# A quarter of the first norm's shift: TensorE multiplies its slab instead of VectorE's running sums

## The chip, the core and the metric

One core of a Trainium2 chip runs the whole program in one launch. The metric is the device time of an execution in microseconds (us). TensorE (PE) multiplies into PSUM, VectorE (DVE) and ScalarE (ACT) do the elementwise work, GpSimd (POOL) and SyncE (SP) issue most of the loads.

## The reference, cut to what matters

The reference is a stack of transformer blocks on 512 tokens of 1024 features (`x`), with a context of 256 tokens (`ctx`). The first thing it computes is a normalised and modulated input, for the tokens with the condition `c` and for the context with `c_ctx`:

```
params(cond) = silu(cond) @ ada_w[0] + ada_b[0]       # 6 x 1024: shift, scale, ...
ax = rms_norm(x,   norm_mix[0]) * (1 + scale(c))     + shift(c)
ac = rms_norm(ctx, norm_mix[0]) * (1 + scale(c_ctx)) + shift(c_ctx)
qx, kx, vx, gx = split(ax @ w_qkvg);  kc, vc = split(ac @ w_qkvg[:, D:4*D])
```

The shift is the first 1024 columns of `silu(cond) @ ada_w[0]`, the scale the next 1024. Everything behind it (retention, a convolution mixer, feed-forward layers, a second block) hangs on `ax` and `ac`.

## The kernel before, in words

Activations are held feature-major: feature tile k (0 to 7) has 128 features on the partitions and the tokens along the row. Weights come in 1 MB slabs of 128 x 2048 floats. Each slab is split in a rounded high part, made by ScalarE (`round_slab`, `w_hi`, L1174), and a rest, made by VectorE (`rest_slab`, `w_lo`, L1697), and each product is three matmuls (high by high, rest by high, high by rest, L529 to L531). The normalised activations are split in the same way.

The order on each engine is the order in which the code stands; engines meet at semaphores. In the start of the program this is what happens.

- SP issues all loads into one queue (L470 to L486): parameter vectors, conditions, `x`, four scale slabs (`early_raw`), four shift slabs (`shift_slab`: two in `ada_raw`, one in `rg`, one in `pre_rows`), the first weight slab, the context (`xc`, which lies in `rs`), the second weight slab, tables.
- The scale is made by TensorE. `scale_part(a)` (L587) multiplies the two silu columns (`silu_c`, stationary, 2 columns) by a scale slab as moving operand, 8 matmuls of 256 columns. ScalarE copies the two rows out (`scale_copy`, L1245, into `normed`), TensorE turns them into columns (L603), and VectorE adds the bias and makes the gains (L1812 to L1756).
- The shift is made by VectorE. `shift_pass(a, j)` (L1782) runs over a 128 x 2048 slab whose rows are features: two SCALAR_TENSOR_TENSOR of 128 x 1024, each with a running sum that gives one column of 128 features. j is 0 for `c`, 1 for `c_ctx`. Quarter a of the shift gives the tiles 2a and 2a+1. `shift_bias` (L1796) adds the bias.
- `norm_tail("mix0", ...)` (L1700) makes the eight tiles of `ax`: for each k VectorE writes `normed` (L1718), ScalarE adds the shift and rounds (`act_hi`, L1226), VectorE makes the rest (`act_lo`, L1710). `normed` has two buffers. Ahead of k = 2, 4 and 6 it calls `last_shifts`, which before this change made quarter 2 ahead of tile 2 and quarter 3 ahead of tile 4. ScalarE rounds the second weight slab between its tiles 3 and 4 (the `mid` of `shifted`, L1222).
- Behind it VectorE makes `w_lo` of the second slab, the context's shift quarters 2 and 3, and then the context's norm tail, eight tiles of 256 tokens (`ctx_hi`, `ctx_lo`).
- TensorE follows: a sum of the context's squares (L573), the first weight slab's two tiles in step with `act_lo` (`tile_pair`), the second slab's two tiles over `ax` (48 matmuls of 512 columns), and then the same slab over the context (48 matmuls of 256 columns), for which it waits until all of `ctx_lo` is there (`pe.wait_ge(lo_ready, 2 * KT)`). From there on the heads of the retention run.

Of the kernel before, what the change touches and what calls it, by code (L numbers as in the profile page):

```python
# [21 lines left out]
P = 128  # L22
D = 1024
KT = D // P
# [56 lines left out]
VEC = {}  # L81
# [11 lines left out]
ALU = mybir.AluOpType  # L93
ACT = mybir.ActivationFunctionType
# [3 lines left out]
def build(nc, slabs, ada, c_row, x_in, ctx_in, vecs, decay, rope1, consts, positions, per_head, out):  # L98
# [6 lines left out]
    with ExitStack() as ctx:  # L105
# [7 lines left out]
        PS = ctx.enter_context(nc.psum_tensor("PS", [P, 8, 512], F32))  # L113
        vec = sb("vec", [P, N_VEC])
        silu_c = sb("silu_c", [P, KT, 2])
        mod = sb("mod", [P, 2 * 6 * KT])
        mod_ctx = sb("mod_ctx", [P, 2 * KT])
# [18 lines left out]
        acc = sb("acc", [P, D])  # L136
# [3 lines left out]
        with ExitStack() as own:  # L140
# [13 lines left out]
            with ExitStack() as ret:  # L154
                with ExitStack() as passing:
                    spare = sb("spare", [P, 2, D], F32, passing)
                ctx_hi = sb("ctx_hi", [P, KT, C], F32R, ret)
                with ExitStack() as passing:
                    ctx_sq = sb("ctx_sq", [P, KT, C], F32, passing)
                ctx_lo = sb("ctx_lo", [P, KT, C], F32R, ret)  # L160
                with ExitStack() as gates:
                    rg = sb("rg", [P, RVT, T], F32, gates)
                rq_hi = sb("rq_hi", [P, RDT, T], F32R, ret)
                rk_hi = sb("rk_hi", [P, RDT, T + C], F32R, ret)
                rs_hi = sb("rs_hi", [P, KEYT, T], F32R, ret)
                with ExitStack() as scores:
                    rs = sb("rs", [P, KEYT, T], F32, scores)
                rs_lo = sb("rs_lo", [P, KEYT, T], F32R, ret)
                with ExitStack() as rows:
                    pre_rows = sb("pre_rows", [P, 3, D], F32, rows)  # L170
                rv_hi = sb("rv_hi", [P, KEYT, RV], F32R, ret)
                rv_lo_x = sb("rv_lo_x", [P, TT, RV], F32R, ret)
                toep = sb("toep", [P, TOEP_X + TOEP_C], F32, ret)
                rope = sb("rope", [P, 2 * (T // GRID_W + GRID_W)], F32, ret)


                rq_lo = (rs_lo[:, 5, :], rs_hi[:, 5, :])
                rk_lo_x = (rs_lo[:, 4, :], rs_hi[:, 4, :])
                rv_lo = [rv_lo_x[:, t, :] for t in range(TT)] + [rv_lo_c[:, t, :] for t in range(CT)]
                ry_hi, ry_lo = rv_hi[:, 0:RVT, :], rv_lo_x[:, 0:RVT, :]  # L180
                shift_slab = [ada_raw[:, 0, :], ada_raw[:, 1, :], rg[:, :, :].rearrange("p a b -> p (a b)"),
                              pre_rows[:, 0:2, :].rearrange("p a b -> p (a b)")]
                ctx_row = pre_rows[:, 2, :]
                scale_rows = normed[0:2, :, :]
                std_c, rstd_c = rs[:, 4, 0:C], rs[:, 5, 0:C]
                xc = rs[:, 0:4, :].rearrange("p a b -> p (a b)").rearrange("p (k t) -> p k t", k=KT)
            with ExitStack() as ffn:
# [267 lines left out]
        @block.sync  # L455
        def _(sp):
            def load(n, j):
                sp.dma_start(raw[:, j, :], slabs[bass.ds(n, 1)].rearrange("o p n -> p (o n)")).then_inc(slab_landed[j], 16)

            def scale_load(a):  # L460
                sp.dma_start(early_raw[:, a, :], ada[4 + a]).then_inc(scale_landed[a], 16)

            def shift_load(a):
                sp.dma_start(shift_slab[a], ada[a]).then_inc(shift_landed[a], 16)

            def x_load(half):
                k = half * (KT // 2)
                sp.dma_start(x[:, k:k + KT // 2, :], x_in[:, k:k + KT // 2, :]).then_inc(x_landed[half], 16)

            sp.dma_start(vec[:, :], vecs).then_inc(vec_landed, 16)  # L470
            scale_load(0)
            sp.dma_start(silu_row[:, :], c_row[0]).then_inc(row_landed, 16)
            sp.dma_start(ctx_row, c_row[1]).then_inc(row_landed, 16)
            x_load(0)
            shift_load(0)
            x_load(1)
            scale_load(1)
            sp.dma_start(early_raw[:, 2:4, :], ada[6:8].rearrange("a p n -> p a n")).then_inc(scale_landed[2], 16)
            shift_load(1)
            load(0, 0)  # L480
            sp.dma_start(xc, ctx_in).then_inc(xc_landed, 16)
            shift_load(2)
            shift_load(3)
            load(1, 1)
            sp.dma_start(rope[:, :], rope1).then_inc(tables_landed, 16)
            sp.dma_start(toep[:, :], decay[0]).then_inc(tables_landed, 16)  # L486
            with sp.Fori(0, n_slabs // 2 - 1) as i:
                for j in range(2):

                    sp.wait_ge(w_lo_done, i * 2 + (j + 1))  # L490
                    load(i * 2 + (2 + j), j)
            if n_slabs % 2:
                sp.wait_ge(w_lo_done, n_slabs - 2)
                load(n_slabs - 1, (n_slabs - 1) % 2)

            for k in range(2, KT + 1, 2):
                sp.wait_ge(x_final, k)
                sp.dma_start(out[:, k - 2:k, :], x[:, k - 2:k, :]).then_inc(out_stored, 16)
            sp.wait_ge(out_stored, 16 * (KT // 2))
# [26 lines left out]
        def _(pe):  # L526
# [55 lines left out]

            pe.wait_ge(consts_set, 2)

            def scale_part(a):

                pe.wait_ge(scale_landed[min(a, 2)], 16)  # L587
                b, at = divmod(a * 256, T)
                for k in range(KT):
                    mm = pe.matmul(PS[0:2, b, at:at + 256], silu_c[:, k, :], early_raw[:, a, k * 256:(k + 1) * 256],  # L590
                                   start=(k == 0), stop=(k == KT - 1))
                mm.then_inc(early_summed, 1)

            pe.wait_ge(silu_c_done, 2)
            scale_part(0)
            norm_sum(nth("mix0"))
            for a in range(1, 4):
                scale_part(a)
            pe.wait_ge(vec_landed, 16)
            for b in range(2):  # L600
                pe.wait_ge(early_copied, b + 1)
                for m in range(4 * b, 4 * b + 4):
                    mm = pe.transpose(PS[:, 3, 2 * m:2 * m + 2], scale_rows[:, b, (m % 4) * P:(m % 4 + 1) * P],  # L603
                                      vec[0:2, VEC["unit"]:VEC["unit"] + 2])
            mm.then_inc(pre_summed, 1)
            context_sum(nth("ctx"))

# [561 lines left out]
        def _(act):  # L1169

            def round_slab(n, i=0, step=2):

                act.wait_ge(slab_landed[n % 2], i * (step * 8) + 16 * (n // 2 + 1))
                act.activation(w_hi[:, n % 2, :], raw[:, n % 2, :], ACT.Copy).then_inc(w_hi_done, 1)  # L1174
# [69 lines left out]
            def scale_copy(b):  # L1244

                act.wait_ge(early_summed, 2 * b + 2)
                act.activation(scale_rows[:, b, :], PS[0:2, b, :], ACT.Copy).then_inc(early_copied, 1)

            scale_copy(0)
            round_slab(0)  # L1250
            act.wait_ge(xc_landed, 16)
            for k in range(KT):
                if k == KT // 2:
                    scale_copy(1)
                act.activation(ctx_sq[:, k, :], xc[:, k, :], ACT.Square).then_inc(sq_ready, 1)
            act.wait_ge(gain_done, 3)
            shifted(0, lambda k: mod[:, k:k + 1], lambda k: act_hi[:, k, :], T, lambda: round_slab(1))
# [422 lines left out]
        def _(dve):  # L1680
            links = [0]

            def link(ins):

                links[0] += 1
                ins.then_inc(vchain, 1)
                dve.wait_ge(vchain, links[0])
# [106 lines left out]

            def shift_bias(sums, m0, m1):

                dve.wait_ge(pre_step, m1)
                dve.wait_ge(vchain, links[0])
                link(dve.tensor_tensor(sums[:, m0:m1], sums[:, m0:m1], vec[:, m0:m1], ALU.add))

# [7 lines left out]
            shift_bias(mod, 0, 4)  # L1808
            rest_slab(0, 0)
            dve.wait_ge(pre_summed, 1)  # L1810
            scales = PS[:, 3, 0:2 * KT].rearrange("p (m two) -> p m two", two=2)
            dve.tensor_tensor(mod[:, KT:2 * KT], scales[:, :, 0], vec[:, KT:2 * KT], ALU.add).then_inc(vchain, 1)  # L1812
            links[0] += 1
            link(dve.tensor_tensor(mod_ctx[:, KT:2 * KT], scales[:, :, 1], vec[:, KT:2 * KT], ALU.add))
            make_gain(0, VEC["norm_mix"], mod_ctx[:, KT:2 * KT])
            make_gain(1, VEC["norm_mix"], mod[:, KT:2 * KT])
            dve.sem_inc(gain_done, 1)
# [3 lines left out]

            def last_shifts(k):

                if k < 6:
                    shift_pass(k // 2 + 1, 0)
                    shift_bias(mod, k + 2, k + 4)

            norm_tail("mix0", lambda k: x[:, k, :], g(1), lambda k: mod[:, k:k + 1],
                      lambda k: act_hi[:, k, :], lambda k: act_lo[:, k, :], T, rstd, last_shifts)
            rest_slab(1, 1)  # L1830
            shift_pass(2, 1)
            shift_pass(3, 1)
            shift_bias(mod_ctx, 0, 8)
            dve.sem_inc(ada_used, 2)
            dve.wait_ge(std_ready, 2)
            link(dve.reciprocal(rstd_c, std_c))
# [875 lines left out]
```

## Time and profile before

| | us |
|---|---|
| median of 3 runs (lowest, highest) | 2232.42 (2231.70, 2233.12) |
| the profiled execution's own time | 2231.61 |
| its span in the trace | 2229.9 |
| PE busy in the span | 2153.0 (97%) |
| DVE busy | 1182.5 (53%) |
| ACT busy | 750.0 (34%) |
| granted PE clock, mean | 0.99 |

PE is busy nearly all through, except in the first fortieth of the span (55.7 us), where it is busy 7 tenths, and in the last. The change lies in that first fortieth. The chain of waits gives 86% of the span to PE, 8% to DVE, 3% to ACT.

### The profile page before, as it was taken

What the parts mean: (1) busy time and instruction counts of PE and PEld (TensorE: products, weight loads), DVE (VectorE), ACT (ScalarE), POOL (GpSimd) and SP (SyncE); (2) the same over time, 40 slices, a digit from 0 to 9 for tenths busy, and PEclk for the clock granted to TensorE, in tenths of its full rate; (3) what the DMA queues carried; (4) which work ended last, traced back from release to release, by engine and by line L of the source; (5) the groups of instructions that cost most, each with busy time, mean ns of one, the idle gap of its engine ahead of it and who ended that gap; (6) DMA issues with size and microseconds to landing.
All of it is one profiled execution on the core that took longest, in us unless ns stands there. A gap on an engine that the chain in (4) does not pass through costs nothing.

```text
span 2229.9 us, 25930 instructions
## 1 busy us (share of the span) xinstructions
PE 2153.0 (97%) x9962; PEld 1756.1 (79%) x9962; DVE 1182.5 (53%) x1548; ACT 750.0 (34%) x1005; POOL 25.1 (1%) x52
## 2 busy tenths in 40 slices
PE   7999999999999999999999999999999998999996
PEld 4888888888788888788888888888568876888885
DVE  6665646456876333545662233367777457422424
ACT  4332322323422122332332222245665524313321
POOL 0000000000000000000000000000000000000000
PEclk9999999999999999999999999999999999999998
DMA  7242323314377222222222222232110011222220
GB/s 307 107 147 75 134 87 111 111 57 147 134 282 280 95 94 94 95 94 94 95 94 94 95 95 94 94 111 86 47 39 21 20 57 57 94 101 91 104 99 38
DMA packets 33026, 232.48 MB, mean 104 GB/s; under 512 B 3776, under 2 KB 4032, under 8 KB 5696
## 3 DMA queue, kind: packets, MB, share of 16 engines
q1 hardware_dynamic: 26192, 185.56, 23.5%
q0 software_dynamic: 5760, 41.95, 5.0%
q10 hardware_dynamic: 1008, 4.07, 0.5%
q8 instruction: 45, 0.74, 0.1%
q14 instruction: 21, 0.17, 0.0%
HBM read 229.46 MB, written 2.10 MB: 104 GB/s over the span
## 4 chain that ended last, share of the span: by engine, by line
PE 86%; DVE 8%; ACT 3%; issue 2%; DMA 1%; SPq 0%; DVEq 0%; ACTq 0%
PE PS L529 27%; PE PS L530 27%; PE PS L531 27%; DVE normed L1718 1%; DMA ada_raw<-ada 1%; PE PS L1038 1%; PE PS L1048 1%; DVE act_lo L1710 1%; DVE w_lo L1697 1%; PE PS L562 1%; ACT w_hi L1174 0%; DVE act_lo L1727 0%; DVE rstd L1706 0%; PE PS L883 0%; DVE rstd L2156 0%
## 5 line engine op out<-in xcount | busy, mean ns | idle before, releaser
L1697 DVE TENSOR_TENSOR w_lo<-raw,w_hi 128x2048 fp32r<-128x2048 f32 x162 | 371.0, 2290 | 546.1 <-ACT w_hi L1174 546.1
L529 PE MATMUL PS<-act_hi,w_hi 128*128 128x512 f32 x1584 | 624.6, 394 | 23.7 <-DVE act_lo L1727 10.7
L1174 ACT ACTIVATE w_hi<-raw 128x2048 fp32r<-128x2048 f32 x162 | 310.2, 1915 | 983.4 <-PE PS L531 979.7
L530 PE MATMUL PS<-act_lo,w_hi 128*128 128x512 f32 x1584 | 619.9, 391 | 0.0
L531 PE MATMUL PS<-act_hi,w_lo 128*128 128x512 f32 x1584 | 619.5, 391 | 0.0
L529 PEld LDWEIGHTS PS<-act_hi,w_hi 128*128 128x128 f32 x1584 | 299.1, 189 | 93.8 <-issue 16.0
L531 PEld LDWEIGHTS PS<-act_hi,w_lo 128*128 128x128 f32 x1584 | 299.4, 189 | 63.0
L530 PEld LDWEIGHTS PS<-act_lo,w_hi 128*128 128x128 f32 x1584 | 299.4, 189 | 61.8 <-issue 1.0
L529 PE MATMUL PS<-hid_hi,w_hi 128*128 128x512 f32 (+1 forms) x672 | 262.1, 390 | 1.0 <-ACT sg L1658 0.9
L530 PE MATMUL PS<-hid_lo,w_hi 128*128 128x512 f32 (+1 forms) x672 | 261.4, 389 | 0.0
L531 PE MATMUL PS<-hid_hi,w_lo 128*128 128x512 f32 (+1 forms) x672 | 261.4, 389 | 0.0
L529 PEld LDWEIGHTS PS<-hid_hi,w_hi 128*128 128x128 f32 x672 | 126.1, 188 | 28.3 <-ACT sg L1658 1.8
L530 PEld LDWEIGHTS PS<-hid_lo,w_hi 128*128 128x128 f32 x672 | 126.1, 188 | 26.2 <-issue 0.2
L531 PEld LDWEIGHTS PS<-hid_hi,w_lo 128*128 128x128 f32 x672 | 126.1, 188 | 26.2
L1766 DVE SCALAR_TENSOR_TENSOR ada_raw<-ada_raw,silu_row 128x1024 f32<-128x1024 f32 x80 | 94.7, 1221 | 17.8 <-DMA ada_raw<-ada 14.0
L2013 DVE TENSOR_TENSOR hraw<-sg,PS 128x512 f32<-128x512 f32 x40 | 25.7, 684 | 108.0 <-PE PS L531 108.0
L2499 DVE TENSOR_TENSOR hraw<-sg 128x512 f32<-128x512 f32 x32 | 20.7, 688 | 94.1 <-ACT sg L1658 94.1
L529 PE MATMUL PS<-w_hi,act_hi 128*128 128x512 f32 x128 | 49.8, 389 | 0.0
L530 PE MATMUL PS<-w_lo,act_hi 128*128 128x512 f32 x128 | 49.8, 389 | 0.0
L531 PE MATMUL PS<-w_hi,act_lo 128*128 128x512 f32 x128 | 49.8, 389 | 0.0
L529 PE MATMUL PS<-rv_hi,w_hi 128*128 128x512 f32 x128 | 49.8, 389 | 0.0
L530 PE MATMUL PS<-rv_lo_x,w_hi 128*128 128x512 f32 x128 | 49.8, 389 | 0.0
(424 smaller groups left out, 2465.8 us busy)
## 6 DMA issues: line engine op xcount, KB each, us to landing
raw<-slabs SPq DMA_DIRECT2D x162, 1024.0 KB, 4.8
ada_raw<-ada POOLq DMA_DIRECT2D x40, 1024.0 KB, 5.0
toep<-decay ACTq DMA_DIRECT2D x4, 768.0 KB, 4.4
early_raw<-ada SPq DMA_DIRECT2D x2, 1024.0 KB, 9.5
x<-x_t SPq DMA_DIRECT2D x2, 1024.0 KB, 10.3
ada_raw<-ada SPq DMA_DIRECT2D x2, 1024.0 KB, 15.4
early_raw<-ada SPq DMA_DIRECT2D x1, 2048.0 KB, 18.6
out_t<-x SPq DMA_DIRECT2D x4, 512.0 KB, 2.6
```

The source lines that it names most:

```text
L529: pe.matmul(o, w[0], a[0], start=first, stop=False)
L530: pe.matmul(o, w[0], a[1], start=False, stop=False)
L531: return pe.matmul(o, w[1], a[0], start=False, stop=last)
L562: pe.matmul(PS[:, b, :], ones[:, :], part, start=(k == 5), stop=(k == 7)).then_inc(sq_used, 1)
L1038: mm = pe.matmul(PS[:, g % 2, hs(h)], lv[:, g % 2, hs(h)], gx[:, c, hs(h)], start=True, stop=True)
L1048: mm = pe.matmul(PS[:, 4 + g % 2, hs(h)], gp[:, c, hs(h)], gy[:, c, hs(h)], start=True, stop=True)
L1174: act.activation(w_hi[:, n % 2, :], raw[:, n % 2, :], ACT.Copy).then_inc(w_hi_done, 1)
L1697: dve.tensor_tensor(w_lo[:, k % 2, :], raw[:, k % 2, :], w_hi[:, k % 2, :].bitcast(F32), ALU.subtract).then_inc(w_lo_done, 1)
L1710: dve.scalar_tensor_tensor(out=lo(k), in0=normed[:, k % 2, 0:width], scalar=shift(k), in1=hi(k).bitcast(F32), op0=ALU.add, op1=ALU.subtrac ...
L1718: dve.scalar_tensor_tensor(out=normed[:, k % 2, 0:width], in0=src(k), scalar=g(k), in1=inverse[:, 0:width], op0=ALU.mult, op1=ALU.mult).th ...
L1766: dve.scalar_tensor_tensor(out=w, in0=w, scalar=1.0, in1=silu_row[:, :], op0=ALU.mult, op1=ALU.mult, accum_out=mod[:, bass.ds(i * KT + (2 ...
L2013: dve.tensor_tensor(hraw[:, m, :], sg[:, m, :], bank(2 + m), ALU.mult).then_inc(hraw_ready, 1)
```

## The change

The host lays out the last quarter of the first shift by columns, as it does for the scale. TensorE multiplies it as it does the scale slabs (`by_slab`), into a third bank. ScalarE copies its two rows of 256 into `acc`. TensorE turns them in two more transposes. VectorE adds the bias to both conditions' tiles 6 and 7 with two more small additions. VectorE's running sums over that slab, for `c` and for `c_ctx`, are gone. Its load stands ahead of the context's load. On ScalarE, `scale_copy(1)` no longer stands between the fourth and fifth of the context's squares but ahead of all of them, with the new copy behind it.

```
@@ SP
             load(0, 0)
+            shift_load(3)
             sp.dma_start(xc, ctx_in).then_inc(xc_landed, 16)
             shift_load(2)
-            shift_load(3)
@@ TensorE
+            def by_slab(o, slab):
+                for k in range(KT):
+                    mm = pe.matmul(o, silu_c[:, k, :], slab[:, k * 256:(k + 1) * 256], start=(k == 0), stop=(k == KT - 1))
+                mm.then_inc(early_summed, 1)
...
             for a in range(1, 4):
                 scale_part(a)
+            pe.wait_ge(shift_landed[3], 16)
+            by_slab(PS[0:2, 2, 0:256], shift_slab[3])
...
+            pe.wait_ge(early_copied, 3)
+            for m in range(2):
+                mm = pe.transpose(PS[:, 3, 2 * (KT + m):2 * (KT + m) + 2], shift_row[:, m * P:(m + 1) * P],
+                                  vec[0:2, VEC["unit"]:VEC["unit"] + 2])
             mm.then_inc(pre_summed, 1)
@@ ScalarE
             round_slab(0)
+            scale_copy(1)
+            act.wait_ge(early_summed, 5)
+            act.activation(shift_row, PS[0:2, 2, 0:256], ACT.Copy).then_inc(early_copied, 1)
             act.wait_ge(xc_landed, 16)
             for k in range(KT):
-                if k == KT // 2:
-                    scale_copy(1)
@@ VectorE
-            scales = PS[:, 3, 0:2 * KT].rearrange("p (m two) -> p m two", two=2)
-            dve.tensor_tensor(mod[:, KT:2 * KT], scales[:, :, 0], vec[:, KT:2 * KT], ALU.add).then_inc(vchain, 1)
-            links[0] += 1
-            link(dve.tensor_tensor(mod_ctx[:, KT:2 * KT], scales[:, :, 1], vec[:, KT:2 * KT], ALU.add))
+            turned = PS[:, 3, 0:2 * KT + 4].rearrange("p (m two) -> p m two", two=2)
+            for j, sums in enumerate((mod, mod_ctx)):
+                for m0, m1, at in ((KT, 2 * KT, 0), (6, KT, KT)):
+                    dve.tensor_tensor(sums[:, m0:m1], turned[:, at:at + m1 - m0, j], vec[:, m0:m1], ALU.add).then_inc(vchain, 1)
+                    links[0] += 1
+            dve.wait_ge(vchain, links[0])
...
             def last_shifts(k):
-                if k < 6:
-                    shift_pass(k // 2 + 1, 0)
-                    shift_bias(mod, k + 2, k + 4)
+                if k == 2:
+                    shift_pass(2, 0)
+                    shift_bias(mod, 4, 6)
...
             rest_slab(1, 1)
             shift_pass(2, 1)
-            shift_pass(3, 1)
-            shift_bias(mod_ctx, 0, 8)
+            shift_bias(mod_ctx, 0, 6)
```

ScalarE between the rounding of the first slab and the first tile of `act_hi`. Before:

```order
L1174 ACTIVATE w_hi<-raw 128x2048 [waits slab_landed0]
L1255 ACTIVATE ctx_sq<-rs 128x256 [waits xc_landed]
L1255 ACTIVATE ctx_sq<-rs 128x256 x3
L1247 ACTIVATE normed<-PS 2x512 [waits early_summed]
L1255 ACTIVATE ctx_sq<-rs 128x256 x4
L1226 ACTIVATE act_hi<-normed,mod 128x512 [waits y_ready,gain_done]
```

The same place after (`acc<-PS 2x256` is the copy of the new shift rows):

```order
L1184 ACTIVATE w_hi<-raw 128x2048 [waits slab_landed0]
L1257 ACTIVATE normed<-PS 2x512 [waits early_summed]
L1263 ACTIVATE acc<-PS 2x256 [waits early_summed]
L1266 ACTIVATE ctx_sq<-rs 128x256 [waits xc_landed]
L1266 ACTIVATE ctx_sq<-rs 128x256 x7
L1236 ACTIVATE act_hi<-normed,mod 128x512 [waits y_ready,gain_done]
```

All eight squares of the context now stand behind the new copy.

VectorE in the norm tail of the tokens, from tile 3 to tile 5. Before:

```order
L1718 SCALAR_TENSOR_TENSOR normed<-x,gain,rstd 128x512 [waits lo_ready]
L1710 SCALAR_TENSOR_TENSOR act_lo<-normed,mod,act_hi 128x512 [waits hi_ready]
L1790 SCALAR_TENSOR_TENSOR spare,mod<-pre_rows,silu_row 128x1024 [waits pre_step,shift_landed3,silu_c_done]
L1790 SCALAR_TENSOR_TENSOR spare,mod<-pre_rows,silu_row 128x1024 [waits pre_step]
L1799 TENSOR_TENSOR mod<-mod,vec 128x2 [waits vchain,pre_step]
L1718 SCALAR_TENSOR_TENSOR normed<-x,gain,rstd 128x512 [waits lo_ready,vchain]
L1710 SCALAR_TENSOR_TENSOR act_lo<-normed,mod,act_hi 128x512 [waits hi_ready]
L1718 SCALAR_TENSOR_TENSOR normed<-x,gain,rstd 128x512 [waits lo_ready]
```

The same place after:

```order
L1729 SCALAR_TENSOR_TENSOR normed<-x,gain,rstd 128x512 [waits lo_ready]
L1721 SCALAR_TENSOR_TENSOR act_lo<-normed,mod,act_hi 128x512 [waits hi_ready]
L1729 SCALAR_TENSOR_TENSOR normed<-x,gain,rstd 128x512 [waits lo_ready]
L1721 SCALAR_TENSOR_TENSOR act_lo<-normed,mod,act_hi 128x512 [waits hi_ready]
L1729 SCALAR_TENSOR_TENSOR normed<-x,gain,rstd 128x512 [waits lo_ready]
```

The running sums over the last quarter and their bias no longer stand between two tiles.

VectorE between the rest of the second slab and the context's norm tail. Before:

```order
L1697 TENSOR_TENSOR w_lo<-raw,w_hi 128x2048 [waits w_hi_done]
L1790 SCALAR_TENSOR_TENSOR rg,mod_ctx<-rg,pre_rows 128x1024 [waits pre_step,shift_landed2,silu_c_done]
L1790 SCALAR_TENSOR_TENSOR rg,mod_ctx<-rg,pre_rows 128x1024 [waits pre_step]
L1790 SCALAR_TENSOR_TENSOR pre_rows,mod_ctx<-pre_rows 128x1024 [waits pre_step,shift_landed3,silu_c_done]
L1790 SCALAR_TENSOR_TENSOR pre_rows,mod_ctx<-pre_rows 128x1024 [waits pre_step]
L1799 TENSOR_TENSOR mod_ctx<-mod_ctx,vec 128x8 [waits vchain,pre_step]
L1836 RECIPROCAL rs<-rs 128x256 [waits vchain,std_ready]
```

The same place after:

```order
L1708 TENSOR_TENSOR w_lo<-raw,w_hi 128x2048 [waits w_hi_done]
L1801 SCALAR_TENSOR_TENSOR rg,mod_ctx<-rg,pre_rows 128x1024 [waits pre_step,shift_landed2,silu_c_done]
L1801 SCALAR_TENSOR_TENSOR rg,mod_ctx<-rg,pre_rows 128x1024 [waits pre_step]
L1810 TENSOR_TENSOR mod_ctx<-mod_ctx,vec 128x6 [waits vchain,pre_step]
L1848 RECIPROCAL rs<-rs 128x256 [waits vchain,std_ready]
```

Two running sums are gone here too.

## Rows read from the trace of the kernel before

**Rows 1.** The page, its head.

```profile
span 2229.9 us, 25930 instructions
```

**Rows 2.** The chain that ended last, 0 to 120 us: start us, us, what.

```profile
5.41 20.54 DMA ada_raw<-ada
...
31.11 2.29 DVE w_lo L1697
...
41.72 2.30 DVE spare L1790 x4
...
55.37 2.30 DVE pre_rows L1790 x4
```

**Rows 3.** Timeline, PE: start, us, engine, line, op, out<-in, count, idle before.

```profile
20.60 10.52 PE L590 MATMUL PS<-early_raw,silu_c 128*2 128x256 f32 x48
...
32.73 0.40 PE L603 MATMUL PS<-vec,normed 2*128 2x2 f32 x4 [1.28 <-ACT normed L1247]
33.06 3.72 PE L573 MATMUL PS<-ctx_sq,ones 128*128 128x256 f32 x16
...
54.27 0.39 PE L529 MATMUL PS<-act_hi,w_hi 128*128 128x512 f32 x1
...
64.92 0.39 PE L531 MATMUL PS<-act_hi,w_lo 128*128 128x512 f32 x1
67.72 0.36 PE L529 MATMUL PS<-ctx_hi,w_hi 128*128 128x256 f32 x1 [2.42 <-DVE ctx_lo L1710]
```

**Rows 4.** Timeline, ACT.

```profile
24.25 0.59 ACT L1247 ACTIVATE normed<-PS 2x512 f32<-2x512 f32 x1 [2.76 <-PE PS L590]
...
30.87 1.33 ACT L1255 ACTIVATE ctx_sq<-rs 128x256 f32<-128x256 f32 x4 [0.54 <-DMA rs<-ctx_t]
32.11 0.57 ACT L1247 ACTIVATE normed<-PS 2x512 f32<-2x512 f32 x1
...
34.83 1.33 ACT L1226 ACTIVATE act_hi<-normed,mod 128x512 fp32r<-128x512 f32 x2 [0.93 <-DVE normed L1718]
...
41.09 0.73 ACT L1226 ACTIVATE act_hi<-normed,mod 128x512 fp32r<-128x512 f32 x1 [0.73 <-DVE normed L1718]
41.72 1.90 ACT L1174 ACTIVATE w_hi<-raw 128x2048 fp32r<-128x2048 f32 x1
```

**Rows 5.** Timeline, DVE.

```profile
33.32 0.15 DVE L1812 TENSOR_TENSOR mod<-PS,vec 128x8 f32<-128x8 f32 x1
33.39 0.15 DVE L1814 TENSOR_TENSOR mod_ctx<-PS,vec 128x8 f32<-128x8 f32 x1
...
33.98 1.42 DVE L1718 SCALAR_TENSOR_TENSOR normed<-x,gain,rstd 128x512 f32<-128x512 f32 x2 [0.16 <-DVE gain L1756]
...
44.24 0.75 DVE L1718 SCALAR_TENSOR_TENSOR normed<-x,gain,rstd 128x512 f32<-128x512 f32 x1
44.91 0.75 DVE L1710 SCALAR_TENSOR_TENSOR act_lo<-normed,mod,act_hi 128x512 fp32r<-128x512 f32 x1
...
50.80 2.28 DVE L1697 TENSOR_TENSOR w_lo<-raw,w_hi 128x2048 fp32r<-128x2048 f32 x1
...
70.32 2.29 DVE L1697 TENSOR_TENSOR w_lo<-raw,w_hi 128x2048 fp32r<-128x2048 f32 x1 [2.74 <-ACT w_hi L1174]
```

**Rows 6.** Timeline, SP: the issue of two loads.

```profile
6.41 0.47 SPq L481 DMA_DIRECT2D rs<-ctx_t  x1
6.91 1.97 SPq L464 DMA_DIRECT2D rg<-ada  x1
```

**Rows 7.** DMA issues, 0 to 60 us: KB each, median us to landing.

```profile
rs<-ctx_t SPq DMA_DIRECT2D x1, 1024.0 KB, 24.4
rg<-ada SPq DMA_DIRECT2D x1, 1024.0 KB, 26.4
```

**Rows 8.** Stretches, PE alone: length, busy us (count), granted clock, DMA share, GB/s.

```profile
45.00:50.00 5.00, 4.29 (x12) 0.66 0.00 0
...
67.70:73.50 5.80, 5.78 (x48) 1.00 0.01 3
```

More of the change, by code:

```diff
@@ L184, in build @@
                 scale_rows = normed[0:2, :, :]
+                shift_row = acc[0:2, 0:256]
                 std_c, rstd_c = rs[:, 4, 0:C], rs[:, 5, 0:C]
@@ L588, in scale_part @@
                 b, at = divmod(a * 256, T)
[L589 to L592, printed above, removed]
+                by_slab(PS[0:2, b, at:at + 256], early_raw[:, a, :])
             pe.wait_ge(silu_c_done, 2)
@@ L1795, in shift_bias @@
             def shift_bias(sums, m0, m1):
-                dve.wait_ge(pre_step, m1)
+                dve.wait_ge(pre_step, min(m1, 6))
                 dve.wait_ge(vchain, links[0])
@@ L2690 @@
         "slabs": slab_stream(a),
-        "ada": np.stack([(by_columns if l == 0 and u == 1 else by_features)(a["ada_w"][l][:, u * D:(u + 1) * D], r * 256)
+        "ada": np.stack([(by_columns if l == 0 and (u == 1 or u == 0 and r == 3) else by_features)(a["ada_w"][l][:, u * D:(u + 1) * D], r * 256)
                          for l in range(2) for u in range(6) for r in range(4)]),
```

## The prediction

> **What bounds the kernel now.** I read the page first, then the chain of waits of the first 120 us, then the timelines of PE, ACT and DVE there, then the landing of the loads. The page says that PE is busy 97% of a span of 2229.9 us [rows 1], so a change of the start can only pay where PE waits in the start. The chain shows who makes it wait: from the landing of a shift slab at 5.41 + 20.54 = 25.95 us the chain lies on DVE, and both pieces that the change takes away stand in it, 2.30 us of running sums for the tokens at 41.72 and 2.30 us for the context at 55.37 [rows 2]. The chain meets PE at 67.72 us: PE had finished the second slab's tiles over the tokens (last matmul at 64.92) and then sat 2.42 us until the last `ctx_lo` was there [rows 3]. This is the gate that counts. Behind it PE runs from one stage into the next. So the change is worth what it moves `ctx_lo` ahead, and at most the 2.42 us of that wait, unless PE's own work ahead of the gate moves too.
>
> **The change part by part.** I follow one instant, the start of the context's matmuls on PE (67.72).
>
> *The load.* The context's load landed at 6.41 + 24.4 = 30.8 us, the next of the same size at 6.91 + 26.4 = 33.3 [rows 6, 7]. The moved shift slab takes the first place, the context the second. TensorE reaches the new matmuls at 20.60 plus three parts. 48 records take 10.52 us with the tail of the last, 16 of them 3.45 us from start to start (47 starts to 30.74) [rows 3], so at about 30.95. The slab is there just then: I add nothing, and if it is late, its lateness adds in full. The load of quarter 2 moves one place back, to 33.3 plus the 2.5 us between two landings, 35.8; DVE wants it at about 38.9, so it is covered.
>
> *TensorE's new work.* One part of 16 records: 3.45 us. The copy of part 1 began 3.65 us after that part's first matmul (24.25 against 20.60) [rows 3, 4], so the new copy begins at 30.95 + 3.65 = 34.6. The copy of 2x512 took 0.57 to 0.59 us, a pass over 128x256 about 0.4 [rows 4]; I take 0.4 for 2x256, so it ends at 35.0. TensorE meanwhile makes the eight old transposes (8 by about 0.085, from 32.73 to 33.06 for four [rows 3]) from 34.4 to 35.05, and then two more, to about 35.3. The trace before does not show what passes from the last transpose to DVE, since DVE was then busy with `w_lo` until 31.11 + 2.29 = 33.40 [rows 2] and had its columns waiting. I take 0.1 us (PE started 0.05 us after a copy of ACT's had ended, 32.11 + 0.57 against 32.73 [rows 3, 4]). So DVE begins its additions at 35.4 instead of 33.32 [rows 5], 2.1 us later, and the two additional ones cost one spacing each, 33.32 to 33.39 [rows 5], 0.15 together. The first `normed` comes at 33.98 + 2.25 = 36.2.
>
> *ScalarE's squares.* They stand behind the new copy now. Four take 1.24 us from start to start (30.87 to 32.11), so eight starting at 34.9 free ACT at 37.4. The first `act_hi` would be due 0.85 us after `normed` (34.83 against 33.98), at 37.1. [rows 4, 5] So ACT decides by 0.3, and the first tile is at 37.4 against 34.83: **+2.6 us**. Its sides: +2.25 if the squares don't bind, +3.3 if copy, transposes and hand-over each take 0.2 to 0.3 more than I took.
>
> *What the tokens' tail loses.* Two running sums and a bias between tile 3 and tile 4: 41.72 to 44.24 [rows 2, 5], **-2.5 us**. But they covered something: ACT's `w_hi` of the second slab, 1.90 us from 41.72 to 43.62, stood beside them [rows 4]. Now tile 4's `act_hi` queues behind it. Counted from the third tile's `act_hi` (41.09): `normed` of tile 4 could start at 41.75 and its `act_hi` at 42.5, but ACT is free at 43.5; it ends at 44.25, and `act_lo` of tile 4, which would be due at 43.85 (two DVE passes behind, by the step of 0.67 between 44.24 and 44.91 [rows 5]), starts at 44.3. **+0.45 us**. Bounds: nothing if DVE's two-buffer lead absorbs it, 1.9 if all of the rounding shows. So `w_lo` of the second slab starts at 50.80 + 2.6 - 2.5 + 0.45 = 51.35 instead of 50.80 [rows 5].
>
> *What the context loses.* Two running sums ahead of its tail: **-2.3 us** [rows 2]. ACT waits idle for this tail, so nothing was covered by them.
>
> *Sum at the gate.* 2.6 - 2.5 + 0.45 - 2.3 = **-1.75 us**: the last `ctx_lo` reaches PE at 65.95 instead of 67.72. Is PE ready then? Its 48 matmuls over the second slab run from 54.27 to 64.92 + 0.23 = 65.15, 10.9 us [rows 3]. They now start when `w_lo` is done, 51.35 + 2.28 = 53.65, not when `tile_pair` ends (the last `act_lo` is there at about 51.4, and its six matmuls take 1.4 us). So they end at 64.55, and 1.4 us of the wait remain. PE's context sum (3.72 us [rows 3]) moves from 33.06 to 35.3 and ends at 39.0, just as the first `act_lo` appears (38.9): nothing.
>
> *Behind the gate.* PE does 5.8 us over the context [rows 8], to 73.5, and wants the third slab, whose `w_lo` ended at 70.32 + 2.29 = 72.6 [rows 5]. That rest follows ACT's rounding, which follows the last `ctx_hi`, so both move together and the 0.9 us stay. I know of nothing behind that is tied to an absolute time: the slabs are loaded when `w_lo` frees a buffer. The gain should arrive at the end whole.
>
> Against the profiled execution: 2231.61 - 1.75 = 2229.86. That execution lay 0.8 us below the median of the runs, so for a median I take 2232.42 - 1.75 = **2230.7 us**.
>
> **The clock as a second opinion.** Between 45 and 50 us the granted clock was 0.66 [rows 8]. With levels of 1 and one half that is 3.4 us at 1.2 GHz, which cost 1.7 us of PE's work. It came after two waits of PE of over 2 us each between the first tiles. Now only one such wait is left (ahead of tile 1), the other went with the running sums. The Trainium skill (TensorE: Matmul & The Clock Gate, "What's actually happening") says that the throttled state is the default and that activity releases it. By that rule the half rate may still come after the remaining wait, or come elsewhere, as in the wait ahead of the gate. If it stays away, `tile_pair` is quicker but `w_lo` gates what follows, and the sum is the same. If it comes in the same place, 1.7 us lengthen `tile_pair` to 54.5, PE ends the slab at 65.4, and 65.95 still decides.
>
> **The rivals.**
> - *The gate opens earlier still.* The squares don't bind and the rounding hides. Then 2.25 - 2.5 - 2.3 = -2.55, of which PE can use only down to its own end, 53.2 + 10.9 = 64.1, so -2.5: 2229.9. For it: DVE's lead of a tile. Against it: ACT's row order is plain, and 1.9 us of rounding is more than the 0.7 that ACT idles per tile [rows 4].
> - *Half clock behind the gate.* PE still waits 1.4 us there, after 11 us of dense work. If the clock falls as it did at 45 us, the cost is up to 1.7 us and the gain is gone: 2232.4. Against it: before, a wait of 2.42 us in the same place left 1.00 in the 5.8 us behind it [rows 8]. A gain that is lost in later hand-overs would give the same number.
> - *Slower: the way through TensorE is too long.* DVE and ACT now idle until PE has multiplied, copied and turned. From the point where the first `act_hi` is more than 2.5 + 2.3 - 0.45 = 4.35 us late the change loses. That happens if the new matmuls run at half clock (3.45 us more, so +6.05 and a net of +1.7: 2234.1), or if the slab lands 1.8 us late. Against it: PE is busy from 20.60 without a pause [rows 3], and the slab takes the place of a load of the same size.
> - *The running sums were covered anyway.* Then nothing is gained and the delay counts: 2232.42 + 2.6 = 2235.0. The chain, which holds both, speaks against it.
>
> **How the numbers follow.** Forecast 64%, earlier gate 13%, gain gone 14%, slower 7%, covered 2%. The likeliest gives 2230.7, its own bounds (+2.25 to +3.3, 0 to 1.9, and the fixed -4.8) -2.5 to +0.4. With some 0.7 us by which medians of such runs may differ (lowest to highest was 1.4), 2229.0 to 2233.0 leaves out the slower cases and some scatter. A measurement of this kernel can tell about 0.2% from no change, 4.5 us. No case but a sum of mishaps goes beyond: within it 95%, faster by more 3%, slower by more 2%.
>
> **What would show it.** First `act_hi` at about 37.4 us, directly behind the eighth square. `w_hi` of the second slab directly ahead of tile 4's `act_hi`, and DVE idle about 0.4 us there. `w_lo` of that slab at 51.3. The context's first matmul at 66.0 with an idle of about 1.4 us ahead of it. Wrong would be: DVE idle beyond 36.3 us, a half clock under the context's matmuls, or a gate that moved by 1.75 us and an end that did not.

## The result and the profile after

| | before | changed |
|---|---|---|
| median of 20 runs each, us | 2231.6 | 2227.89 |
| lowest, highest | 2229.66, 2233.63 | 2226.16, 2229.23 |
| ratio, 95% interval | | 0.9981 (0.9975 to 0.9988) |
| profiled execution, its span | 2231.61, 2229.9 | 2228.23, 2226.6 |

The changed kernel is 4.2 us faster by the ratio (2.7 to 5.6 by its interval), 3.7 by the medians. The forecast was a gain of 1.75, to 2230.7, and its range of 2229.0 to 2233.0 lies above the measured median. The time of the kernel before had been taken from three runs, 2232.42; twenty gave 2231.6, and 99 more beside the experiments gave 2231.3 to 2231.73 in their three groups. So 0.8 us of the distance to the forecast is the base, the rest the change.

The stretch that the prediction worked out came as it said. The timeline of PE in the kernel after:

```profile
20.63 10.52 PE L589 MATMUL PS<-early_raw,silu_c 128*2 128x256 f32 x48
30.99 3.62 PE L589 MATMUL PS<-pre_rows,silu_c 128*2 128x256 f32 x16
34.54 0.65 PE L609 MATMUL PS<-vec,normed 2*128 2x2 f32 x8
35.07 0.28 PE L613 MATMUL PS<-vec,acc 2*128 2x2 f32 x2
35.38 3.72 PE L574 MATMUL PS<-ctx_sq,ones 128*128 128x256 f32 x16
...
42.85 0.66 PE L530 MATMUL PS<-act_hi,w_hi 128*128 128x512 f32 x1 [2.22 <-DVE act_lo L1721]
...
65.89 0.35 PE L530 MATMUL PS<-ctx_hi,w_hi 128*128 128x256 f32 x1 [0.73 <-DVE ctx_lo L1721]
...
71.70 0.40 PE L530 MATMUL PS<-w_hi,act_hi 128*128 128x512 f32 x1
```

The new matmuls follow the scale's without a gap. The gate, PE's first matmul over the context, is at 65.89 instead of 67.72 [rows 3], and the idle ahead of it is 0.73 us instead of 2.42. ACT in the same stretch:

```profile
34.64 0.38 ACT L1263 ACTIVATE acc<-PS 2x256 f32<-2x256 f32 x1 [2.87 <-PE PS L589]
34.92 2.54 ACT L1266 ACTIVATE ctx_sq<-rs 128x256 f32<-128x256 f32 x8
37.38 1.32 ACT L1236 ACTIVATE act_hi<-normed,mod 128x512 fp32r<-128x512 f32 x2
...
44.25 1.90 ACT L1184 ACTIVATE w_hi<-raw 128x2048 fp32r<-128x2048 f32 x1
46.05 1.32 ACT L1236 ACTIVATE act_hi<-normed,mod 128x512 fp32r<-128x512 f32 x2
```

The first `act_hi` follows the eighth square directly, at 37.38 against 34.83 [rows 4], and tile 4's follows the rounding directly. DVE:

```profile
35.39 0.23 DVE L1825 TENSOR_TENSOR mod<-PS,vec 128x8 f32<-128x8 f32 x2 [1.97 <-PE PS L613]
...
36.20 1.42 DVE L1729 SCALAR_TENSOR_TENSOR normed<-x,gain,rstd 128x512 f32<-128x512 f32 x2 [0.16 <-DVE gain L1767]
38.11 0.75 DVE L1721 SCALAR_TENSOR_TENSOR act_lo<-normed,mod,act_hi 128x512 fp32r<-128x512 f32 x1 [0.50 <-ACT act_hi L1236]
...
46.79 0.75 DVE L1721 SCALAR_TENSOR_TENSOR act_lo<-normed,mod,act_hi 128x512 fp32r<-128x512 f32 x1 [0.30 <-ACT act_hi L1236]
...
51.25 2.28 DVE L1708 TENSOR_TENSOR w_lo<-raw,w_hi 128x2048 fp32r<-128x2048 f32 x1
```

DVE waits 1.97 us for the turned columns, begins at 35.39 (33.32 in [rows 5]), and loses 0.30 us at tile 4. Its rest of the second slab starts at 51.25 (50.80 in [rows 5]).

So this part explains 1.83 us at the gate and 1.85 at the third slab (71.70 against 73.55, the first row of the next fence). Where is the other half? From 74 to 1587 us PE's timelines in the two traces lie 1.8 us apart, but for two stretches, 581 to 593 us (half rate in after) and 948 to 961 us (half rate in before), behind each of which the distance is 1.8 again. Then one step follows that stays. The timelines of PE of before (from its third slab on), of after, and of `round_earlier`, a variant of after that is described below:

```profile
73.55 0.40 PE L529 MATMUL PS<-w_hi,act_hi 128*128 128x512 f32 x1
...
1588.74 4.05 PE L912 MATMUL PS<-kh,cqr 100*128 100x128 f32 x8 [2.33 <-issue]
```

```profile
1587.07 2.40 PE L922 MATMUL PS<-kh,cqr 100*128 100x128 f32 x8 [2.33 <-issue]
```

```profile
1587.24 4.08 PE L922 MATMUL PS<-kh,cqr 100*128 100x128 f32 x8 [2.33 <-issue]
```

The same eight matmuls take 4.05 us in the one execution and 2.40 in the other. Their stretches, PE alone (length, busy us, granted clock, DMA share, GB/s), of before and then of after:

```profile
1587.00:1592.00 5.00, 3.26 (x8) 0.73 0.00 0
```

```profile
1587.00:1592.00 5.00, 4.34 (x21) 1.00 0.00 0
```

The clock had fallen to 1.2 GHz in before and stayed at 2.4 in after. But `round_earlier`, which has all of the change in it, shows the slow form as well, so the change does not take this stretch away. It explains why these two profiles are 3.4 us apart, and not why the medians of twenty runs are 3.7 apart. What does must differ between the kernels in the mean.

### The profile page after: what moved, and what is told of

It reads as the page before. It is cut to its first block, busy times and chain, and to the rows that moved or that the text cites. A ratio compares the mean times of both kernels' runs of the same rounds, so it can differ in the third digit from the quotient of the medians.

```text
span 2226.6 us, 25956 instructions
## 1 busy us (share of the span) xinstructions
PE 2154.5 (97%) x9980; PEld 1756.7 (79%) x9980; DVE 1178.3 (53%) x1541; ACT 750.7 (34%) x1006; POOL 25.2 (1%) x52
## 4 chain that ended last, share of the span: by engine, by line
PE 87%; DVE 8%; ACT 3%; issue 2%; DMA 1%; SPq 0%; ACTq 0%; DVEq 0%
PE PS L530 27%; PE PS L531 27%; PE PS L532 27%; DVE normed L1729 1%; PE PS L1048 1%; PE PS L1058 1%; DVE act_lo L1721 1%; PE PS L589 1%; DVE w_lo L1708 1%; PE PS L563 1%; ACT w_hi L1184 1%; DMA x<-x_t 1%; DVE act_lo L1738 0%; DVE rstd L1717 0%; PE PS L893 0%
```

## The experiments

Two theories are compared here. **Clock at the gate:** the change moves the gate by 1.8 us, and by that it also shortens PE's idle ahead of it; in before this idle often brings half rate over the matmuls behind it, which the one profile of before didn't show. **Elsewhere:** the change does something else, in some other place. The first four expectations (`after_late`, `before_late_1`, `before_late_2`, `round_earlier`) call this one 'change', and set against it 'place': the rest of the gain comes from where the clock falls in the later stages, which would hang on when they run. Clock at the gate was formed after those four runs. All runs were made in five rounds, 11 executions each beside 33 of before in each of three groups (medians 2231.73, 2231.3 and 2231.66). A median of 11 is uncertain by some 0.5 us and a difference of two by some 0.7, since single executions scatter by 1.3 us (one standard deviation).

### Moving the gate alone

One instruction ahead of the context's norm tail on DVE, over columns that nobody reads any more; 276 columns in after, 231 and 512 in before:

```
             dve.sem_inc(ada_used, 2)
             dve.wait_ge(std_ready, 2)
+            dve.reciprocal(std[:, 0:276], std[:, 0:276])
```

> The changed kernel with one more VectorE instruction ahead of the context's norm tail, a reciprocal over 276 columns of a tile that nobody reads any more, some 1.8 us long. It puts the gate (PE's first matmul over the context) back to about 67.7 us, where it was before the change, and leaves all else of the change in. Theory 'place' (the 1.8 us at the gate are what the change does, the rest of the gain of 3.7 us comes from where in the program the clock falls to half rate, which hangs on when the later stages run): the time of the kernel before, 2231.6, a ratio of 1.000 within 0.001. Theory 'change' (something else in the change gives the other 1.9 us): 2229.7, ratio 0.9991.

Measured: 2232.58, ratio 1.0004 (0.9995 to 1.0013). The gate went back by 1.7 us and the time by 4.7, past the kernel before. The changed kernel with a late gate has lost all of its gain, so the gain lies in the gate and what hangs on it, the times of the later stages among that. "Elsewhere" had 2229.7, 'place' 2231.6.

> The kernel before with a reciprocal over 231 columns ahead of the context's norm tail, some 1.5 us, gate at 69.2 to 69.3 us. Theory 'change' and the plain sum: the delay arrives whole, 2231.6 + 1.55 = 2233.1, ratio 1.0007. Theory 'place': the time behind the gate is not constant, so the total may move by anything from -0.4 to +3.5 us against before; if the half-rate stretch in the last block (at 1589 us in the trace of before) is gone, the total stays at about 2231.4.

Measured: 2234.54, ratio 1.0012 (1.0003 to 1.0021): 2.8 us above its group's 2231.73 for a gate that its trace has 1.4 later (69.08).

> The kernel before with a reciprocal over 512 columns ahead of the context's norm tail, 3.35 us, gate at 71.1 us. Plain sum and 'change': 2231.6 + 3.35 = 2234.95, ratio 1.0015. Theory 'place': between 2233 and 2236.8, by whether a half-rate stretch falls on dense matmuls (each costs up to 1.7 us).

Measured: 2235.49, ratio 1.0018 (1.0009 to 1.0027): 3.8 us for a gate 3.3 later (71.00). So a delay costs 3.0 us more than itself between the gates of after and `after_late`, and 1.4 and 0.5 more past before's own, which the scatter leaves uncertain. 'Place' had allowed almost any time for these two, so they don't test it. The gate of `after_late` and the stretches of PE behind it:

```profile
67.60 0.35 PE L530 MATMUL PS<-ctx_hi,w_hi 128*128 128x256 f32 x1 [2.47 <-DVE ctx_lo L1721]
```

```profile
66.00:68.00 2.00, 0.40 (x3) 1.00 0.00 0
68.00:71.00 3.00, 3.00 (x17) 0.51 0.02 5
71.00:74.00 3.00, 3.00 (x25) 0.92 0.14 22
```

and the same of after:

```profile
66.00:68.00 2.00, 2.00 (x18) 1.00 0.03 8
68.00:71.00 3.00, 3.00 (x28) 1.00 0.00 0
71.00:74.00 3.00, 3.00 (x19) 1.00 0.67 205
```

Between 68 and 71 us PE began 17 matmuls in `after_late` and 28 in after. There is half rate directly behind a wait of 2.47 us. The first trace of before had as long a wait, 2.42 us, and 1.00 behind it: the length of the wait alone doesn't tell.

### The kernel before, looked at again

> The kernel before, unchanged, for a second trace of it. 'Clock at the gate': half rate behind the gate (67.7 to 73 us) in the one trace or not, by chance; where it is, the 48 matmuls over the context take more than their 5.8 us and the third slab's first matmul comes up to 1.7 us later than 73.55. The time is that of before, 2231.6.

Measured: 2231.27, ratio 0.9998 (0.9989 to 1.0007). PE in the second trace of the unchanged kernel:

```profile
40.45 0.50 PE L529 MATMUL PS<-act_hi,w_hi 128*128 128x512 f32 x1 [2.13 <-DVE act_lo L1710]
45.83 0.50 PE L529 MATMUL PS<-act_hi,w_hi 128*128 128x512 f32 x1 [0.92 <-DVE act_lo L1710]
67.85 0.36 PE L529 MATMUL PS<-ctx_hi,w_hi 128*128 128x256 f32 x1 [3.34 <-DVE ctx_lo L1710]
75.17 0.40 PE L529 MATMUL PS<-w_hi,act_hi 128*128 128x512 f32 x1
```

```profile
45.00:50.00 5.00, 4.17 (x18) 0.99 0.00 0
...
68.00:71.00 3.00, 3.00 (x19) 0.66 0.02 5
71.00:74.00 3.00, 3.00 (x22) 0.77 0.15 22
```

Here is what the first trace had not shown. The gate is in the same place, but the half rate that lay between 45 and 50 us in the first trace (0.66 in [rows 8]) lay elsewhere, PE was through with the second slab 0.8 us sooner and waited 3.34 us, and behind the wait the clock fell. The context's 48 matmuls took 75.17 - 67.85 = 7.3 us instead of 5.8: 1.5 us lost.

Yet this execution took no longer than the first (2231.27 against 2231.61), for the later stages differ too. From the third slab's first matmul to the end of the span it needed 2229.6 - 75.17 = 2154.4 us, the first one 2229.9 - 73.55 = 2156.4. Sixteen matmuls of a later stage in the first trace and in the second (granted clock from 1700 to 1706 us 0.72 and 1.00):

```profile
1702.13 3.51 PE L1038 MATMUL PS<-gx,lv 128*128 128x128 f32 x16
```

```profile
1703.58 1.95 PE L1038 MATMUL PS<-gx,lv 128*128 128x128 f32 x16
```

So the time of one profiled execution can't show what the gate is worth; the gate has to be read from its own stretch, and the worth from medians.

### Keeping PE busy in the wait

The first retention head is written out ahead of the loop, so that it alone can have more instructions; `before_peeled` has only that, `before_filled` also nine matmuls in the wait.

```
-            with pe.Fori(0, RH) as h:
+            def retention_head(h, fill=0, sum_here=False):
                 n0 = h * 8
...
                 pe.wait_ge(banks_free, n0 + 6)
+                for _ in range(fill):
+                    pe.matmul(bank(4), w_hi[:, 1, 0:P], act_hi[:, 0, :], start=True, stop=True)
                 pe.wait_ge(lo_ready, 2 * KT)
...
+            retention_head(0, 9)
+            with pe.Fori(1, RH) as h:
+                retention_head(h)
```

> The kernel before with TensorE's first retention head written out ahead of the loop over the other three, and no instruction more or less that computes. It is the base for the next run. Both theories: the time of before, 2231.7, within 0.7.

Measured: 2232.58, ratio 1.0005 (0.9996 to 1.0014), 0.9 above what was expected and 1.3 above before in its group. Its third slab is at 75.07, as in `before_again`, and its clock behind the gate:

```profile
68.00:71.00 3.00, 3.00 (x16) 0.52 0.02 5
```

> As before_peeled, with nine matmuls of 512 columns (0.23 us each, 2.05 in all, into the bank that is overwritten next) in the wait of 2.42 us ahead of the context's matmuls in the first head. Nothing moves: the gate stays at 67.7 and PE's idle ahead of it falls to about 0.4 us. Theory 'clock at the gate' (in before the idle of 2.4 us brings half rate over the 48 matmuls behind it in many executions, in after the idle of 0.7 does not, and that is the second half of the gain): 1.2 to 1.9 us below before_peeled, about 2230.0, and no half-rate stretch between 67 and 74 us. Theory 'elsewhere' (the rest of the gain comes from another place of the program): no difference to before_peeled, 2231.7.

Measured: 2230.54, ratio 0.9997 (0.9988 to 1.0006), 2.0 us below `before_peeled` for nine matmuls more. Against before itself it is 0.8 below the 2231.3 of its group, which is not clear of none. PE of `before_filled`:

```profile
67.72 0.39 PE L529 MATMUL PS<-ctx_hi,w_hi 128*128 128x256 f32 x1 [1.24 <-DVE ctx_lo L1716]
73.57 0.40 PE L529 MATMUL PS<-w_hi,act_hi 128*128 128x512 f32 x1
```

```profile
68.00:71.00 3.00, 3.00 (x27) 1.00 0.02 5
71.00:74.00 3.00, 3.00 (x25) 1.00 0.21 25
```

The gate has not moved, the idle is shorter, the clock is at 2.4 GHz, and the 5.85 us behind the gate are those of before's first trace.

> The changed kernel with the reciprocal of after_late (gate at 67.6) and nine matmuls of 512 columns in TensorE's wait of 2.47 us ahead of the gate (first retention head written out ahead of the loop). Theory 'clock at the gate': the late gate alone costs its 1.7 us, 2227.9 + 1.7 = 2229.6 to 2230.3, some 2 us below after_late, as before_filled (2230.5) was below before_peeled. Rival 'elsewhere': no difference to after_late, 2232.6.

Measured: 2229.6, ratio 0.9993 (0.9984 to 1.0002). It is 1.7 us above after with a gate 1.6 later, and 3.0 us below `after_late`. It also has the first head written out, which `after_late` has not. No version of after has that edit alone, so the 3.0 us stand for both edits. The table has the gate, PE's idle ahead of it, the third slab's first matmul, the distance between the two, and the rest of the span behind the third slab, in one trace each. The medians are those of all executions.

| run | gate | idle | third slab | difference | rest | median |
|---|---|---|---|---|---|---|
| before, first trace | 67.72 | 2.42 | 73.55 | 5.83 | 2156.4 | 2231.6 |
| before_again | 67.85 | 3.34 | 75.17 | 7.32 | 2154.4 | 2231.27 |
| before_peeled | 67.76 | 3.42 | 75.07 | 7.31 | 2156.3 | 2232.58 |
| before_filled | 67.72 | 1.24 | 73.57 | 5.85 | 2154.7 | 2230.54 |
| before_late_1 | 69.08 | 4.82 | 76.16 | 7.08 | 2152.9 | 2234.54 |
| before_late_2 | 71.00 | 5.69 | 79.37 | 8.37 | 2154.5 | 2235.49 |
| after | 65.89 | 0.73 | 71.70 | 5.81 | 2154.9 | 2227.89 |
| after_late | 67.60 | 2.47 | 74.90 | 7.30 | 2156.4 | 2232.58 |
| after_late_filled | 67.45 | 0.35 | 73.30 | 5.85 | 2156.4 | 2229.6 |

With idle of 2.4 us or more, five of six traces have half rate behind the gate; with 1.24 us or less none of three has. "Elsewhere" falls: `before_filled` has the gate and all other work of `before_peeled`, and is 2.0 us faster. 'Place' finds no support: the rest takes 2156.4 us behind a third slab at 73.55 and 2154.7 behind one at 73.57, and 2152.9 to 2156.4 over all, in no order with its start. But these are single traces, and a small difference of the rest between the kernels in the mean is not excluded.

What stays open is the size. Where half rate follows the wait it costs 1.5 us in most of these traces (2.5 in `before_late_2`), while the medians put the effect at 1.9 (after against before, beyond the 1.8 of the gate), 2.0 and 3.0 us (the two fillings), and at only 0.8 where `before_filled` is set against before instead of `before_peeled`. With 0.7 us of uncertainty on a difference of two medians of 11 all but the 3.0 agree with 1.5. How often half rate comes behind the gate of before was not counted: one of its two traces has it.

### The load in its old place

```
-            shift_load(3)
             sp.dma_start(xc, ctx_in).then_inc(xc_landed, 16)
             shift_load(2)
+            shift_load(3)
```

> The changed kernel with the load of the slab that TensorE multiplies in its old place, behind the context's and the other shift slab's. It lands at 35.7 instead of 30.9 us. By the sum TensorE's new matmuls, the copy, the transposes, the first normed and the squares behind the copy all move by 4.75 us, and the gate with them, to 70.6; PE's end of the second slab moves as well, so its idle at the gate stays below 1 us. Both theories: the changed kernel's time + 4.75, 2232.6, ratio to before 1.0004; if the half clock comes at the gate after all, 1.7 more.

Measured: 2234.55, ratio 1.0017 (1.0008 to 1.0026), 6.7 us above after instead of 4.75. PE of `load_last`:

```profile
35.90 5.19 PE L589 MATMUL PS<-pre_rows,silu_c 128*2 128x256 f32 x16 [4.68 <-DMA pre_rows<-ada]
...
72.36 0.36 PE L530 MATMUL PS<-ctx_hi,w_hi 128*128 128x256 f32 x1 [0.73 <-DVE ctx_lo L1721]
```

```profile
35.00:40.00 5.00, 4.10 (x12) 0.66 1.01 419
```

The slab landed where it was expected, but after 4.68 us of idle the 16 records began at half rate and took 5.19 us instead of 3.62. Gate 72.36 instead of 65.89: 6.5 us, and the time follows. This is the mechanism of the slower rival (new matmuls at half rate), here together with a load that is late. Without the move of the load ahead of the context's the change would cost more than it gives.

### The two terms of ScalarE

`round_earlier` moves the rounding of the second slab ahead of tile 2; `split_and_round` also puts four of the squares ahead of the new copy:

```
-                    if mid is not None and k == KT // 2:
+                    if mid is not None and k == 2:
...
-            act.wait_ge(early_summed, 5)
-            act.activation(shift_row, PS[0:2, 2, 0:256], ACT.Copy).then_inc(early_copied, 1)
             act.wait_ge(xc_landed, 16)
             for k in range(KT):
+                if k == 4:
+                    act.wait_ge(early_summed, 5)
+                    act.activation(shift_row, PS[0:2, 2, 0:256], ACT.Copy).then_inc(early_copied, 1)
```

> The changed kernel with ScalarE's rounding of the second slab ahead of tile 2 of act_hi instead of ahead of tile 4: ScalarE idles 3.48 us there while VectorE makes its running sums over quarter 2. The sum says: DVE's idle of 0.30 us ahead of act_lo of tile 4 goes, w_lo of the second slab starts 0.45 us earlier (50.8), the gate is at 65.45 instead of 65.89, and the time is 0.45 us below the changed kernel's, 2227.4, ratio to before 0.9979. By theory 'place' the total may be off that by a half-rate stretch more or less, 1.7 us.

> The changed kernel with two edits on ScalarE: four of the context's squares ahead of the new copy and four behind it, and the rounding of the second slab ahead of tile 2 of act_hi. By the sum: the first act_hi hangs on DVE instead of on ScalarE, 0.3 us earlier, and DVE's wait of 0.3 us ahead of act_lo of tile 4 is gone (0.45 with what follows): gate at 65.1, the time 0.75 us below the changed kernel's 2227.9, 2227.1, ratio to before 0.998.

Measured: 2227.36, ratio 0.9981 (0.9972 to 0.999), and 2227.39, ratio 0.998 (0.9971 to 0.9989). Both are 0.5 us below after, which these runs can't tell from none. The gate of `split_and_round`:

```profile
65.09 0.36 PE L530 MATMUL PS<-ctx_hi,w_hi 128*128 128x256 f32 x1 [0.31 <-DVE ctx_lo L1722]
```

It is 0.8 us earlier than that of after, as the sum had it (65.1). DVE's idle at tile 4 is gone, and `act_hi` follows DVE. In `round_earlier` the whole start of that execution lay 0.67 us late (its first `normed` at 36.86 instead of 36.20), and its gate was at 66.15, 65.5 without that. The terms are right in the traces; in the times they drown.

### More of VectorE's work in its new wait

DVE waits 1.97 us for TensorE now. `two_early` puts the running sums over quarter 2 there, with their slab loaded ahead of the context, and spreads the context's squares between the tiles of `act_hi`, with TensorE's sum of them behind `tile_pair`:

```
+            shift_pass(2, 0)
+            shift_bias(mod, 4, 6)
             dve.wait_ge(pre_summed, 1)
...
-            context_sum(nth("ctx"))
...
                 tile_pair(0, 0, act, lo_ready, 0).then_inc(slab_done, 1)
+                if sum_here:
+                    context_sum(nth("ctx"))
```

> The changed kernel, and VectorE's running sums over quarter 2 moved into its wait of 2 us for TensorE (their slab loaded ahead of the context), and the context's squares spread between the tiles of act_hi, with TensorE's sum of them behind the first slab's tiles. By the sum, DVE reaches the last ctx_lo at 63.9, and TensorE (3.7 us of sums now behind tile_pair) ends the second slab at 64.6 and sets the gate: 1.3 us below the changed kernel, 2226.6. But TensorE idles 3 us ahead of the first tile; if half rate follows, up to 1.7 us of that is lost, 2228.3.

> two_early with twelve matmuls of 512 columns, 2.75 us, in TensorE's wait ahead of the first tile, so that it does not sit idle there. By 'clock': no half-rate stretch between 38 and 64 us, gate at 64.6, 2226.6 in all executions; 0 to 1.7 us below two_early.

Measured: 2228.05, ratio 0.9986 (0.9977 to 0.9995), and 2228.8, ratio 0.9984 (0.9975 to 0.9993): no better than after. DVE of `two_early`:

```profile
49.25 2.28 DVE L1719 TENSOR_TENSOR w_lo<-raw,w_hi 128x2048 fp32r<-128x2048 f32 x1
56.26 1.75 DVE L1861 RECIPROCAL rs<-rs 128x256 f32<-128x256 f32 x1 [2.17 <-ACT rs L1216]
```

The rest of the second slab is 2.0 us earlier than in after, and then DVE stands 2.17 us for the context's root, which hangs on TensorE's sum at 52.10 behind the first slab, so the context's norm starts at 56.26, where it starts in after at 56.24. The wait came back in another place. In `two_early_filled` the clock stayed at 2.4 GHz from 35 to 65 us and the reciprocal came at 55.86, still with a wait of 1.42 us. The expectation had counted TensorE's end of the slab and left out who waits for the sum. No version was clearly faster than after.

## Why the prediction was wrong

*The chain and the gate: right.* The piece that counts is the arrival of the last `ctx_lo` on PE.

*The load, TensorE's work, the hand-over: right.* New matmuls at 30.99 (30.95 said), copy at 34.64 (34.6), additions at 35.39 (35.4), first `normed` at 36.20 (36.2). The unseen hand-over was at the small end of its bounds.

*The squares decide by 0.3, +2.6: right.* 37.38 against 34.83 is 2.55.

*-2.5 and +0.45 at tile 4, -2.3 for the context: right.* `w_lo` at 51.25 (51.35 said). The idle at tile 4 was 0.30, said 0.4.

*The sum at the gate, 1.75 us: right,* 1.83 measured.

*Is PE ready: off by half.* Its idle at the gate was 0.73 us, not 1.4. Half rate between 43 and 46.4 us (the clock stood at 0.80 from 40 to 45 us and at 0.86 from 45 to 50) made `tile_pair` end later, as the prediction had reckoned for that case (0.55 left), though it took the clock to stay up in its main line.

*The clock: the step that failed.* The prediction put half rate behind the gate down as a risk of the changed kernel, and argued against it that "a wait of 2.42 us in the same place left 1.00 in the 5.8 us behind it". That was one execution. A second trace of the same kernel has 3.34 us of idle there and 0.66 behind it, and pays 1.5 us. So the kernel before bore a cost in some of its executions (how many was not counted) that its one profile did not show, the change cut the idle to 0.73 us and with it the cost, and the sum lacked a term of about -1.9. Half rate behind the gate costs 1.5 in a trace, which is most of it if it comes in nearly all executions of before; if it comes in fewer, as the 0.8 between before and `before_filled` may say, more than 0.4 stays unexplained. The sentence that the change is worth what it moves `ctx_lo` ahead was wrong for the same reason: here PE's idle had a price beyond its length. The Trainium skill's rule that the throttled state is the default and activity releases it (TensorE: Matmul & The Clock Gate, "What's actually happening") was cited; what it makes of the time was then weighed only for the changed kernel. The traces agree with it: idle filled with matmuls left the clock up (1.00 in `before_filled`), unfilled idle did not (0.52 in `before_peeled`); the first trace of before, with 2.42 us unfilled and 1.00 behind it, shows that idle of this length does not always bring it down.

*The base.* 2232.42 from three runs was 0.8 us above the median of twenty. With single executions that scatter by 1.3 us, a median of three is uncertain by some 0.9. So this part of the miss is chance. The range allowed 0.7 for it, and the two misses had the same sign.

*The rival with the earlier gate* gave PE's own end, 64.1, as its limit. That lies ahead of its gate at 65.2 and limits nothing; its -2.5 stands without it.

*The slower rival* did not come, but its mechanism is real: in `load_last` the new matmuls ran at half rate, where PE had sat idle for 4.68 us ahead of them.

## What to carry to other kernels

Where PE waits and dense matmuls follow, count the wait and a possible 1.5 us of half rate behind it, in the kernel before as well as in the changed one; a profile is one draw of several, so look at the place in two or three traces before calling the clock steady there. When the wait can't be removed, a few matmuls into a bank that is overwritten next are worth trying: here they gave 2.0 us of 2232 against the same kernel with the first head written out, and no gain that these runs can tell against the kernel before. Work that moves off the critical engine moves its hand-over as well: name who waits for the last result of it before counting the gain.

## What the runs showed of the hardware that was not expected

- The same program puts its half-rate stretches in different places from one execution to the next: of two traces of before one has 0.66 at 45 to 50 us and 1.00 behind the gate, the other 0.99 and 0.66. One stretch cost 1.5 to 1.7 us where nothing took the loss up again (7.3 instead of 5.8 us up to the third slab, 3.51 instead of 1.95 for 16 matmuls at 1702 us, 4.05 instead of 2.40 for eight at 1588) and nothing that stayed where PE waited for another engine behind it: behind the stretches at 581 us (after) and 948 us (before) the two traces were 1.8 us apart as ahead of them.
- Earlier half rate moved PE's idle at the gate. In the first trace of before it lay late in the first slab's tiles (0.66 at 45 to 50 us), and PE then idled 2.42 us and ran on at 1.00. In `before_again` and `before_peeled` it lay sooner, PE idled 3.34 and 3.42 us, and half rate followed. But in `after_late` it followed 2.47 us as well.
- 16 records of the new product took 3.62 us right behind other matmuls and 5.19 us after 4.68 us of idle.
